# Attention scores: the products with the keys' low parts on 64 rows of the array, two neighbouring pieces side by side

## The chip, the cores and the metric

The kernel runs on one core of one Trainium2 chip. The time is in device microseconds (us) from one execution on the chip. The profile is of one such execution, with the starts of all instructions on each engine: PE is the matmul side of TensorE, PEld its weight loads, DVE is VectorE, ACT is ScalarE, POOL is GpSimd, SP issues DMAs.

## What is computed

One layer of a decoder trunk over 2048 tokens of width 1024. A combined input projection feeds three token mixers (trailing pooling, forgetting attention, a state-space layer); each is gated, lifted back to 1024, merged with sigmoid gates, projected and normalised. The change touches the attention alone, which has 8 heads of width 64:

```python
def fox_attention(q, k, v, f_logit):          # q, k, v: (1, 2048, 8, 64)
    logf = jax.nn.log_sigmoid(f_logit.astype(jnp.float32))
    fcum = jnp.cumsum(logf, axis=1)
    ...
    def one_block(args):                      # 128 queries at a time
        qi, fqi, bi = args
        scores = jnp.einsum('bqhd,bkhd->bhqk', qi, k, preferred_element_type=jnp.float32) * scale
        bias = jnp.transpose(fqi, (0, 2, 1))[..., None] - fk[:, :, None, :]
        q_pos = bi * Q_BLOCK + jnp.arange(Q_BLOCK)
        mask = key_pos[None, :] <= q_pos[:, None]
        logits = jnp.where(mask[None, None], scores + bias, -jnp.inf)
        p = jax.nn.softmax(logits, axis=-1)
        return jnp.einsum('bhqk,bkhd->bqhd', p, v.astype(jnp.float32))
```

Everything is in float32, and the kernel works with numbers split into a rounded high part and the remainder, the low part, so that a float32 product is made of several matmuls.

## The kernel before, in words

The program has three stages: the input projection with the pooling and state-space branches (to about 600 us), the attention stage `stage_attend` (about 600 to 1530 us), and the lift, merge and output projection. The change is in `stage_attend`, in what it writes for TensorE.

The attention stage goes through 8 heads, by a loop over four heads, one over three, and the last head written out by itself (`final`). In a head the 2048 queries are 16 tiles of 128 (`t`). The keys that tile t may see, (t+1) x 128 of them, are cut into pieces of up to 512 (`pieces`), so there are 1, 2, 3 or 4 pieces in tiles 0 to 3, 4 to 7, 8 to 11 and 12 to 15: 40 in a head. Pieces are numbered n through a head, and piece n is summed in the PSUM bank `s_ps[n % 3]`.

A head of 64 fills half of the array's 128 rows, and the kernel uses the other half for the split. `q_st` holds the high part of the scaled queries in rows 0 to 63 and their low part in rows 64 to 127. `k_hh` holds the high part of the keys in both halves, `k_ll` their low part in both halves. `q_tmp` holds, in rows 64 to 127, the high part of the scaled queries once more, from which the low part was formed. A piece takes two matmuls of 128 rows into the same bank: `q_st` with `k_hh` (L1572) and `q_st` with `k_ll` (L1573), which together give all four partial products. Each matmul has a weight load of its own (the stationary operand is the 128x128 tile of `q_st`).

The order on TensorE within a head is written out by hand. For each t: `queries` of tile t+1 (its first three pieces), a batch of `fill` matmuls, the fourth piece of tile t+1 if there is one, the products with the values of an earlier pair of tiles (`values`, L1598), and then `turn` of tile t, which transposes its weights by pieces (L1584), with some fill matmuls in between. The fill matmuls (L1628) belong to the gate projection: it has nothing to do with the attention and is spread over the stage by a plan of fixed counts (`fill_plan`), 128x512 matmuls one after another. At the start of a head the values are transposed by 16 matmuls of 64 rows (L1645, `vT` is 64 rows high).

The other engines in the stage: DVE subtracts the forget row and takes the maximum from `s_ps` (L1464) and then frees the bank (`s_free`); ACT takes the exponential (L1398) and the high part of the transposed weights (L1419), DVE their low part (L1543).

The loop that the diff replaces waits on TensorE for a free bank before a piece's first matmul, and counts `s_full` up with its second one.

Of the kernel before, what the change touches and what calls it, by code (L numbers as in the profile page):

```python
# [25 lines left out]
P = 128  # L26
# [8 lines left out]
HD = 64  # L35
# [32 lines left out]
def keep_warm(pe, ps, ident, n):  # L68


    for _ in range(n):
        pe.matmul(ps[:, 0:P], ident[:], ident[:], start=True, stop=True)
# [1059 lines left out]
S_PIECES = sum(-(-(t + 1) // 4) for t in range(Q_TILES))  # L1132
# [3 lines left out]
def stage_attend(nc, io, scr, kept, ident, mask, x_hi, x_lo, x_raw, gw_hi, gw_lo, gw_raw):  # L1136
# [4 lines left out]
    with ExitStack() as ctx:  # L1141
# [8 lines left out]
        k_hh = kept.k_hh  # L1150
# [3 lines left out]
        k_ll, q_st, q_tmp, vT, f_row = kept.k_ll, kept.q_st, kept.q_tmp, kept.vT, kept.f_row  # L1154
# [12 lines left out]
        s_ps = [ctx.enter_context(nc.psum_tensor(f"s_ps{i}", [P, BANK], F32)) for i in range(3)]  # L1167
# [20 lines left out]
        def pieces(t):  # L1188

            n0 = sum(-(-(a + 1) // 4) for a in range(t))  # L1190
            keys = (t + 1) * P
            return [(n0 + j, j * BANK, min(BANK, keys - j * BANK)) for j in range(-(-keys // BANK))]
# [5 lines left out]
        def pieces_to(t):  # L1198

            return pieces(t)[-1][0] + 1  # L1200
# [362 lines left out]

        @block.tensor
        def _(pe):
            def queries(at, t, part=slice(None)):

                for n, k0, keys in pieces(t)[part]:
                    if n >= 3:
                        pe.wait_ge(s_free, at(S_PIECES, n - 2))  # L1570
                    ps = s_ps[n % 3][:, 0:keys]
                    pe.matmul(ps, q_st[:, t * P:(t + 1) * P], k_hh[:, k0:k0 + keys], start=True, stop=False)  # L1572
                    last = pe.matmul(ps, q_st[:, t * P:(t + 1) * P], k_ll[:, k0:k0 + keys], start=False, stop=True)  # L1573
                    last.then_inc(s_full, 1)

            def turn(at, t, fill):

                pe.wait_ge(p_ready, at(Q_TILES, t + 1))
                for j, (n, k0, keys) in enumerate(pieces(t)):
                    if j:  # L1580
                        fill((t, j))
                    pe.wait_ge(t_lo, at(PT_USES, n + 1))
                    for a in range(keys // P):
                        last = pe.transpose(t_ps[n % 2][:, a * P:(a + 1) * P],  # L1584
                                            s_sb[t % 2][:, k0 + a * P:k0 + (a + 1) * P], ident[:])
                    last.then_inc(t_full, 1)

            def values(at, p, final):

                pe.wait_ge(t_lo, at(PT_USES, pieces_to(2 * p + 1) + 2))  # L1590
                if p:
                    pe.wait_ge(y_ready, at(9, p + (1 if final else 0)))
                last_key = 2 * p + 1
                for k in range(last_key + 1):

                    q = slice(P, 2 * P) if k == last_key else slice(0, 2 * P)
                    for j, pt in enumerate((pt_hi, pt_lo)):
                        mm = pe.matmul(o_ps[:, 0, q], v_st[:, k, :], pt[:, k, q], start=(k == 0 and j == 0),  # L1598
                                       stop=(k == last_key and j == 1))
                if p == 7 or (final and p == 0):  # L1600
                    pe.wait_ge(inv_ready, at(1, 2 if final and p else 1))
                    pe.sem_inc(passed)
                    mm = pe.transpose(o_ps[0:Q_TILES, 1, 0:P], row_inv[:, 0:Q_TILES], ident[:])
                mm.then_inc(o_full, 1)

            def head(at, phase, final=False):

                    filled = [0]

                    def fill(slot):  # L1610
                        for _ in range(fill_counts[slot]):
                            piece, r = divmod(filled[0], 3 * KT)
                            j, c = divmod(piece, NCH)

                            fresh = phase == 1 and j == 0
                            if fresh:
                                k, (w, x) = r // 3, ((gw_hi, x_lo), (gw_hi, x_hi), (gw_lo, x_hi))[r % 3]
                            else:
                                k, (w, x) = ((r, (gw_hi, x_lo)) if r < KT else
                                             ((r - KT) // 2, ((gw_hi, x_hi), (gw_lo, x_hi))[(r - KT) % 2]))  # L1620
                            filled[0] += 1
                            if r == 0:
                                if c == 0:
                                    pe.wait_ge(gw_split, at(G_TILES, j + 1))
                                pe.wait_ge(g_ready, at(G_TILES * NCH, piece + 1))
                            if fresh and r % 3 == 0:
                                pe.wait_ge(x2_split, c * KT + k + 1)
                            mm = pe.matmul(g_ps[c][:], w[j % 2][:, k, :], x[:, k, c * BANK:(c + 1) * BANK],  # L1628
                                           start=(r == 0), stop=(r == 3 * KT - 1))
                            if r == (3 * KT - 3 if fresh else KT - 1):  # L1630
                                mm.then_inc(x_lo_used, 1)
                            if r == 3 * KT - 1:
                                mm.then_inc(g_done, 1)

                    if phase == 0:
                        fill("start")
                    pe.wait_ge(kq_low, at(2, 2))
                    pe.wait_ge(q_hi, at(1, 1))
                    queries(at, 0)
                    pe.wait_ge(v_loaded, at(16, 16))  # L1640
                    pe.sem_inc(passed)
                    for b in range(2):
                        for t in range(8):
                            k = 8 * b + t
                            last = pe.transpose(t_ps[b][:, t * HD:(t + 1) * HD], vT[:, k * P:(k + 1) * P],  # L1645
                                                ident[0:HD, 0:HD])
                        last.then_inc(t_full, 1)
                    if phase == 1:
                        fill("start")
                    for t in range(Q_TILES):  # L1650

                        if t + 1 < Q_TILES:
                            queries(at, t + 1, slice(0, 3))
                        fill((t, 0))
                        if t + 1 < Q_TILES:
                            queries(at, t + 1, slice(3, 4))
                        if t % 2 == 0 and t >= 2:
                            values(at, t // 2 - 1, final)
                        turn(at, t, fill)
                    fill("end")  # L1660
                    values(at, 7, final)
                    fill("tail")

            pe.sem_inc(g_ready, NCH)  # L1664
            for phase in range(2):
                with pe.Fori(0, PHASE_HEADS - phase) as i:
                    head(lambda k, c: i * k + (c + phase * PHASE_HEADS * k), phase)
            head(lambda k, c: (HEADS - 1) * k + c, 1, True)
            pe.wait_ge(s_free, HEADS * S_PIECES)
            keep_warm(pe, s_ps[0], ident, WARM_END)  # L1670
# [563 lines left out]
```

## Time and profile before

| | |
|---|---|
| time before | 1897.28 us, median of 2 runs (1896.65 to 1897.91) |
| span of the profiled execution | 1897.9 us; the time of that execution is 1897.91 us, so nothing to speak of lies around the span |
| TensorE busy (PE) | 1880.5 us, 99% of the span, 10349 matmuls |
| weight loads (PEld) | 1611.9 us, 85% |
| DVE / ACT / POOL | 59% / 38% / 24% |
| granted TensorE clock, mean | 0.998 of full speed |

A matmul's row shows its start and a modelled end. Matmuls are pipelined: in a dense stream the rows overlap, and what a matmul costs is read from the distance between two starts, not from its duration. The same holds for weight loads, which run beside the matmul before.

### The profile page before, as it was taken

Reading aid. Unit: us, or ns where it says so; the run is one execution under the profiler, and the core shown is the slowest. Engines: PE = TensorE matmul, PEld = TensorE weight load, DVE = VectorE, ACT = ScalarE, POOL = GpSimd, SP = SyncE. Lnnn points to the kernel's source line nnn. Section 1 sums busy time; section 2 is a strip of 40 time slices with the busy share of each in tenths; the row PEclk is TensorE's granted clock in tenths of the full one; section 3 lists DMA queues with packets and bytes.
Section 4 is the critical chain, followed back from the end, with each engine's and each line's share of the span. In section 5 each row is a group of like instructions: output and inputs, shape, how many; then the busy total and the mean of one; then the engine's idle time right before and its main releaser. Section 6 shows DMA issues by size and latency. Waiting matters only on the chain. (4 is left out here: it accounts for less than half of the span.)

```text
span 1897.9 us, 30532 instructions
## 1 busy us (share of the span) xinstructions
PE 1880.5 (99%) x10349; PEld 1611.9 (85%) x10349; DVE 1123.9 (59%) x2370; ACT 720.4 (38%) x1105; POOL 450.8 (24%) x595
## 2 busy tenths in 40 slices
PE   9999999999999999999999999999999999999998
PEld 7888887888887888888888788888888889999997
DVE  5554225564235665746656675565656688766776
ACT  3121013111024565555545655555555542121111
POOL 2948920399000000010100001000010002223322
PEclk9999999999999999999999999999999999999999
DMA  7132235322432143161432714224152486666542
GB/s 197 67 101 89 88 111 186 80 89 89 151 128 100 63 128 85 45 158 57 126 82 68 228 51 133 77 77 131 49 153 74 157 294 199 189 180 183 166 133 89
DMA packets 111335, 230.22 MB, mean 121 GB/s; under 512 B 11544, under 2 KB 61320, under 8 KB 107640
## 3 DMA queue, kind: packets, MB, share of 16 engines
q1 hardware_dynamic: 96752, 168.69, 27.7%
q0 software_dynamic: 13920, 59.46, 11.9%
q10 hardware_dynamic: 576, 1.05, 0.2%
q8 instruction: 38, 0.62, 0.1%
q14 instruction: 49, 0.40, 0.1%
HBM read 159.29 MB, written 69.27 MB: 120 GB/s over the span
## 5 line engine op out<-in xcount | busy, mean ns | idle before, releaser
L1628 PE MATMUL g_ps<-x_hi,w_hi 128*128 128x512 f32 x768 | 305.9, 398 | 0.0
L1628 PE MATMUL g_ps<-x_hi,w_lo 128*128 128x512 f32 x768 | 305.6, 398 | 0.0
L1543 DVE TENSOR_TENSOR pt_lo<-t_ps,pt_hi 128x512 fp32r<-128x512 f32 (+2 forms) x320 | 193.2, 610 | 150.0 <-ACT pt_hi L1419 145.3
L1628 PE MATMUL g_ps<-x_lo,w_hi 128*128 128x512 f32 x768 | 231.7, 406 | 1.2 <-PEq L1664 1.2
L1419 ACT ACTIVATE pt_hi<-t_ps 128x512 fp32r<-128x512 f32 (+2 forms) x320 | 170.6, 533 | 154.8 <-PE t_ps L1584 149.2
L763 PE MATMUL tile_ps<-x_hi,w_hi 128*128 128x512 f32 x720 | 223.7, 392 | 0.1
L763 PE MATMUL tile_ps<-x_hi,w_lo 128*128 128x512 f32 x720 | 221.8, 389 | 0.0
L763 PE MATMUL tile_ps<-x_lo,w_hi 128*128 128x512 f32 x720 | 221.8, 389 | 0.0
L1306 POOL DMA_DIRECT2D mixT<-y_out x63 | 33.8, 536 | 678.5 <-DVE y_out L1487 601.0
L1584 PE MATMUL t_ps<-ident,s_sb 128*128 128x128 f32 x1088 | 173.1, 274 | 2.5 <-DVE v_st L1528 2.5
L1464 DVE CUSTOM_DVE_ANT_0 s_sb<-s_ps,f_row 128x512 f32<-128x512 f32 (+3 forms) x288 | 161.1, 597 | 15.0 <-PE s_ps L1573 15.0
L323 ACT ACTIVATE w_hi<-w_lo_raw 128x1024 fp32r<-128x1024 f32 x47 | 49.9, 1061 | 312.3 <-DMA w_lo_raw<-in_w_tiles 312.3
L1628 PEld LDWEIGHTS g_ps<-x_hi,w_lo 128*128 128x128 f32 x768 | 144.8, 189 | 25.3
L1628 PEld LDWEIGHTS g_ps<-x_hi,w_hi 128*128 128x128 f32 x768 | 145.1, 189 | 24.7
L1398 ACT ACTIVATE s_sb<-s_sb,neg_max 128x128 f32<-128x128 f32 (+15 forms) x128 | 153.3, 1198 | 24.7 <-DVE neg_max L1478 24.6
L1584 PEld LDWEIGHTS t_ps<-ident,s_sb 128*128 128x128 f32 x1088 | 131.9, 140 | 36.2 <-DVE v_st L1528 3.0
L763 PEld LDWEIGHTS tile_ps<-x_hi,w_hi 128*128 128x128 f32 x720 | 134.6, 188 | 29.4 <-issue 1.4
L763 PEld LDWEIGHTS tile_ps<-x_lo,w_hi 128*128 128x128 f32 x720 | 135.2, 188 | 28.2
L763 PEld LDWEIGHTS tile_ps<-x_hi,w_lo 128*128 128x128 f32 x720 | 135.2, 188 | 28.1
L1628 PEld LDWEIGHTS g_ps<-x_lo,w_hi 128*128 128x128 f32 x768 | 137.0, 190 | 23.3 <-PEq L1664 1.3
L2063 PE MATMUL u_ps<-y_hi,wu_hi 128*128 128x256 f32 x512 | 144.1, 281 | 0.8 <-PEq L1141 0.8
L2063 PE MATMUL u_ps<-y_lo,wu_hi 128*128 128x256 f32 x512 | 144.5, 282 | 0.0
(319 smaller groups left out, 3595.5 us busy)
## 6 DMA issues: line engine op xcount, KB each, us to landing
w_lo_raw<-in_w_tiles SPq DMA_DIRECT2D x95, 512.0 KB, 3.7
gateT<-g_out SPq DMA_DIRECT2D x96, 256.0 KB, 3.0
gate<-gateT SPq DMA_DIRECT2D x62, 384.0 KB, 4.7
qkvT<-zout SPq DMA_DIRECT2D x24, 512.0 KB, 3.2
x_lo_raw<-in_xT SPq DMA_DIRECT2D x20, 512.0 KB, 9.7
silT<-zout SPq DMA_DIRECT2D x16, 512.0 KB, 2.7
k_ll<-qkvT POOLq DMA_DIRECT2D x16, 512.0 KB, 7.3
q_st<-qkvT POOLq DMA_DIRECT2D x16, 512.0 KB, 9.2
```

Of the source, the lines that this page charges most:

```text
L323: act.activation(w_hi[par][:], w_raw[par][:], ACT.Copy).then_inc(w_split_hi, 1)
L763: last = pe.matmul(tile_ps[par][:, c * BANK:(c + 1) * BANK], w[par][:, k, :], x[:, k, c * BANK:(c + 1) * BANK], start=(k == 0 and j == 0), ...
L1306: pool.dma_start(scr["mixT"][bass.ds(row, HD), p * 2 * P:(p + 1) * 2 * P], y_out[p % 2]).then_inc(y_stored, 16)
L1398: act.activation(row, row, ACT.Exp, bias=neg_max[t % 2][:], accum_out=row_sum[:, t:t + 1]).then_inc(p_ready, 1)
L1419: act.activation(pt_hi[:, k0 // P:(k0 + keys) // P, (t % 2) * P:(t % 2 + 1) * P], t_ps[n % 2][:, 0:keys].rearrange("p (k q) -> p k q", q=P ...
L1464: return dve.tensor_tensor_reduce(s_sb[t % 2][:, k0 + a:k0 + b], s_ps[n % 3][:, a:b], f, 1.0, -3e38, ALU.subtract, ALU.max, mx[t % 2][:, c ...
L1543: dve.tensor_tensor(pt_lo[part], t_ps[n % 2][:, 0:keys].rearrange("p (k q) -> p k q", q=P), pt_hi[part].bitcast(F32), ALU.subtract).then_i ...
L1584: last = pe.transpose(t_ps[n % 2][:, a * P:(a + 1) * P], s_sb[t % 2][:, k0 + a * P:k0 + (a + 1) * P], ident[:])
L1628: mm = pe.matmul(g_ps[c][:], w[j % 2][:, k, :], x[:, k, c * BANK:(c + 1) * BANK], start=(r == 0), stop=(r == 3 * KT - 1))
L2063: mm = pe.matmul(u_ps[d % 2][:, n, :], w, y[:, k, :], start=(k == k0 and j == 0), stop=(k == k1 - 1 and j == 2))
```

## The change

In `queries`, two neighbouring pieces of a query tile are now taken together. Their two products with `k_hh` (128 rows each, into two banks) come first. The products with `k_ll` come after both, on 64 rows each: the first piece's with rows 0 to 63 of `q_st` and `k_ll`, the second piece's with rows 64 to 127 of `q_tmp` and `k_ll`, into the two banks. Both 64-row halves have the queries' high part as the stationary operand. So for a paired piece the product of the two low parts is left out, and the other three remain. A piece that has no neighbour in its call (the only one, the third, or the fourth) keeps its 128-row product with `k_ll`. In the last head nothing is paired. The counts of `s_full` stay at one for each piece.

```diff
-            def queries(at, t, part=slice(None)):
-
-                for n, k0, keys in pieces(t)[part]:
-                    if n >= 3:
-                        pe.wait_ge(s_free, at(S_PIECES, n - 2))
-                    ps = s_ps[n % 3][:, 0:keys]
-                    pe.matmul(ps, q_st[:, t * P:(t + 1) * P], k_hh[:, k0:k0 + keys], start=True, stop=False)
-                    last = pe.matmul(ps, q_st[:, t * P:(t + 1) * P], k_ll[:, k0:k0 + keys], start=False, stop=True)
-                    last.then_inc(s_full, 1)
+            def queries(at, t, part=slice(None), paired=True):
+
+                group = pieces(t)[part]
+                step = 2 if paired else 1
+                for i in range(0, len(group), step):
+                    some = group[i:i + step]
+                    for n, k0, keys in some:
+                        if n >= 3:
+                            pe.wait_ge(s_free, at(S_PIECES, n - 2))
+                        pe.matmul(s_ps[n % 3][:, 0:keys], q_st[:, t * P:(t + 1) * P], k_hh[:, k0:k0 + keys],
+                                  start=True, stop=False)
+                    for half, (n, k0, keys) in enumerate(some):
+                        rows = slice(half * HD, (half + 1) * HD) if len(some) == 2 else slice(0, P)
+                        q = q_tmp if half else q_st
+                        pe.matmul(s_ps[n % 3][:, 0:keys], q[rows, t * P:(t + 1) * P], k_ll[rows, k0:k0 + keys],
+                                  start=False, stop=True).then_inc(s_full, 1)
...
-                    queries(at, 0)
+                    queries(at, 0, paired=not final)
...
-                            queries(at, t + 1, slice(0, 3))
+                            queries(at, t + 1, slice(0, 3), not final)
                         fill((t, 0))
                         if t + 1 < Q_TILES:
-                            queries(at, t + 1, slice(3, 4))
+                            queries(at, t + 1, slice(3, 4), not final)
```

## Rows read from the trace of the kernel before

**Rows 1.** The page: busy time of the engines, and granted clock in 40 slices
```profile
PE 1880.5 (99%) x10349; PEld 1611.9 (85%) x10349; DVE 1123.9 (59%) x2370; ACT 720.4 (38%) x1105; POOL 450.8 (24%) x595
...
PEclk9999999999999999999999999999999999999999
```

**Rows 2.** Busy time by stretch, attention stage: us, PE, PEld, DVE, ACT, POOL, clock, DMA
```profile
600.00:1070.00 470.00, 469.14 (x2702) 403.19 (x2703) 289.69 (x799) 270.27 (x431) 32.97 (x60) 1.00 0.36 103
```

**Rows 3.** PE's waits, whole span: us in total, times, longest (its longest one)
```profile
PE t_ps L1584 <- DVE v_st L1528: 2.5, 1, 2.5
```

**Rows 4.** PE by form: score products of pieces of 512 and 128 keys
```profile
L1573 PE MATMUL s_ps<-k_ll,q_st 128*128 128x512 f32 x224 | 88.0, 393 | 0.0
...
L1573 PE MATMUL s_ps<-k_ll,q_st 128*128 128x128 f32 x32 | 8.8, 275 | 0.0
```

**Rows 5.** PE in order of time, two pieces of 512: start, us, instruction
```profile
863.17 0.48 PE L1572 MATMUL s_ps<-k_hh,q_st 128*128 128x512 f32 x1
863.49 0.39 PE L1573 MATMUL s_ps<-k_ll,q_st 128*128 128x512 f32 x1
863.72 0.40 PE L1572 MATMUL s_ps<-k_hh,q_st 128*128 128x512 f32 x1
863.95 0.40 PE L1573 MATMUL s_ps<-k_ll,q_st 128*128 128x512 f32 x1
864.19 0.84 PE L1628 MATMUL g_ps<-x_lo,w_hi 128*128 128x512 f32 x3
```

**Rows 6.** PE and PEld in order of time, from 128 rows to 64 rows
```profile
607.84 0.27 PE L1573 MATMUL s_ps<-k_ll,q_st 128*128 128x128 f32 x1
608.04 0.27 PE L1645 MATMUL t_ps<-ident,vT 64*128 64x64 f32 x1
...
607.78 0.19 PEld L1573 LDWEIGHTS s_ps<-k_ll,q_st 128*128 128x128 f32 x1
608.04 1.07 PEld L1645 LDWEIGHTS t_ps<-ident,vT 64*128 64x128 f32 x16
```

**Rows 7.** PE and PEld in order of time, from 64 rows back to 128
```profile
609.03 0.22 PE L1645 MATMUL t_ps<-ident,vT 64*128 64x64 f32 x1
609.18 0.39 PE L1572 MATMUL s_ps<-k_hh,q_st 128*128 128x256 f32 x1
609.40 0.28 PE L1573 MATMUL s_ps<-k_ll,q_st 128*128 128x256 f32 x1
...
609.17 0.19 PEld L1572 LDWEIGHTS s_ps<-k_hh,q_st 128*128 128x128 f32 x1
609.28 0.19 PEld L1573 LDWEIGHTS s_ps<-k_ll,q_st 128*128 128x128 f32 x1
```

**Rows 8.** PE and PEld in order of time, matmuls and transposes all on 128 rows
```profile
742.16 0.28 PE L1598 MATMUL o_ps<-pt_lo,v_st 128*128 128x256 f32 x1
742.28 0.22 PE L1598 MATMUL o_ps<-pt_hi,v_st 128*128 128x128 f32 x1
742.34 0.28 PE L1598 MATMUL o_ps<-pt_lo,v_st 128*128 128x128 f32 x1
742.46 0.62 PE L1584 MATMUL t_ps<-ident,s_sb 128*128 128x128 f32 x4
742.84 0.47 PE L1628 MATMUL g_ps<-x_hi,w_hi 128*128 128x512 f32 x1
...
742.28 0.19 PEld L1598 LDWEIGHTS o_ps<-pt_lo,v_st 128*128 128x128 f32 x1
742.42 0.42 PEld L1584 LDWEIGHTS t_ps<-ident,s_sb 128*128 128x128 f32 x4
742.81 0.19 PEld L1628 LDWEIGHTS g_ps<-x_hi,w_hi 128*128 128x128 f32 x1
742.92 0.19 PEld L1628 LDWEIGHTS g_ps<-x_hi,w_lo 128*128 128x128 f32 x1
```

**Rows 9.** DVE: its waits for scores, and its next step after Rows 5
```profile
DVE s_sb L1464 <- PE s_ps L1573: 42.6, 37, 8.1
...
864.41 0.68 DVE L1464 CUSTOM_DVE_ANT_0 s_sb<-s_ps,f_row 128x512 f32<-128x512 f32 x1
```

## The prediction

> **What bounds the kernel now.** I began with the page's busy times: PE is busy 99% of the span, at full granted clock in every slice, with DVE next at 59% [rows 1]. The change lies in the attention stage, so the second view is the busy time by stretch: of 470 us PE fills 469 [rows 2]. A busy PE may still hide waits, since ends are modelled, so the third view is the list of what PE waited for: in the whole span its longest entry is one wait of 2.5 us [rows 3]. The fill matmuls cover every other wait. So TensorE's own stream sets the time in this stage, and a change to it is priced by the distances between starts, not by durations or by waits. What PE gains or loses there moves the end by as much, because everything behind (the rest of the fill, the next head) stands in the same queue.
>
> The fourth view is PE in order of time around two neighbouring pieces of 512 [rows 5]. The first product's successor comes 0.32 us later, because transposes stood just before; after that the starts are 0.23 apart, the dense rate: a 512-key product costs 0.23 us although its row says 0.39. A 256-column product costs 0.12 and a 128-column one 0.06 where the loads are ahead [rows 8]; a 384-column one lies between, 0.18 (an estimate from 0.12 and 0.23).
>
> **What is removed.** A pair forms wherever a call of the scores has two neighbouring pieces: tiles 4 to 15, one pair each (the third and fourth pieces stay single), so 12 in a head and 84 in the seven heads that are paired. Second pieces have 128, 256 and 384 keys in tiles 4, 5 and 6 and 512 in the nine others. In each pair two 128-row products with the keys' low parts go (together 0.46 us for 512 and 512); the instructions are as many as before, two matmuls with two loads, now on 64 rows. In the whole kernel there are 224 such products of 512 and 32 of 128 [rows 4], as many of 256 and 384, 320 in all, of which 168 are touched. If the halves ran perfectly side by side and nothing else were lost, a pair would save the shorter product: 0.23, 0.18, 0.12 or 0.06, which is 9 x 0.23 + 0.36 = 2.43 us a head and 17 us in seven. That is the most that the change can bring: 0.9%, under the 2% that a measurement of this kernel can tell from no change.
>
> **What is added: two changes between 128 and 64 rows in each pair.** This is the cost that decides, and the trace of before has it, since the transposes of the values (L1645) use 64 rows, at the start of each head. I laid three places beside each other.
>
> Into 64 rows [rows 6]: the load of the 128-row product L1573 starts at 607.78 and takes 0.11 (the distance of two loads that wait for nothing else, [rows 7, 8]), so its 128 columns stream from 607.89 to 607.95. The first 64-row load starts only at 608.04, 0.09 to 0.10 after the stream has ended, and takes 0.06 (16 of them in 1.07 us: 15 distances and one row of 0.14). Dead time of the array: 0.16 us.
>
> Back to 128 rows [rows 7]: the last 64-row transpose starts at 609.03, its 64 columns are through by 609.06, the next load starts at 609.17, 0.11 after that, and takes 0.11 (the following load starts at 609.28). Dead time: 0.22 us. The product after it does not start until 609.40 for the same reason.
>
> Without a change of rows [rows 8]: the load of the first L1584 transpose starts at 742.42 while the matmul before it (load at 742.28, stream from 742.39 to 742.45) is still streaming, and the load of L1628 at 742.81 starts with the last transpose. These are also changes between products and transposes, and no load waits for the array to empty. So what waits in [rows 6, 7] is the change of rows, not the transpose. The pattern is the same at all eight heads, with a semaphore wait next to it (into 64 rows) or without one (back, in the first four heads).
>
> In a pair the product ahead is 512 columns long and has its own load behind it, so only the dead times count: 0.16 in, 0.22 out.
>
> **What the two 64-row products take.** The second one's load must follow the first one's, at the 0.06 distance of 64-row loads [rows 6], and may run while the first streams; then both stream together. So they take 0.06 + 0.23 for 512 and 512. That two 64-row products run side by side at all is shown by no row: in the trace of before 64-row work is in one half only. The bounds are 0.23 (no offset) and 0.46 (one after the other); I take side by side with the offset, because the two name different rows and different banks.
>
> The Trainium skill, "TensorE: Matmul & The Clock Gate", section "LDWEIGHTS (loading the stationary operand)", says that a load's time goes by its columns and that a load of few rows takes as long as one of 128. The rows differ: 64x128 loads stand 0.06 apart, 128x128 loads 0.11 [rows 6, 8]. By the page both loads of a pair would be 0.11 instead of 0.06, some 0.1 us more for a pair and some 8 us more in all.
>
> The same page, section "Part 3: Packing small matmuls", gives a second tile's start as about 4 ns after the first. No row here shows two tiles at once. By it the offset of 0.06 falls away, and the sum comes to 15 us.
>
> **The sum.** For a pair: dead 0.16, products, dead 0.22, less what is removed.
> - 512 with 512: 0.16 + 0.29 + 0.22 - 0.46 = +0.21 us, nine in a head.
> - 512 with 384: 0.16 + 0.24 + 0.22 - 0.41 = +0.21.
> - 512 with 256: 0.16 + 0.23 + 0.22 - 0.35 = +0.26.
> - 512 with 128: 0.16 + 0.23 + 0.22 - 0.29 = +0.32.
>
> A head: 9 x 0.21 + 0.79 = 2.68 us; seven heads: +18.8 us. The bounds of this case: without the offset the 512 pairs cost 0.15 and the 384 one 0.20, 2.13 a head, +15 us; with 128-row loads of 0.11 in both places 0.31, 0.31, 0.31 and 0.37, 3.78 a head, +26 us.
>
> **The waits.** The wait for a free bank of the second piece now stands ahead of the first piece's second product, and `s_full` of the first piece comes later by the second piece's first product and the dead time, some 0.5 us. Who waits for it is DVE. For [rows 5], DVE came to the first piece at 864.41, half a microsecond after it was ready, and it waited for scores only 37 times out of 320 pieces [rows 9]. Behind it stands a whole tile of fill and values before PE needs the tile's weights. I price this at nothing; without that cover it would cost up to 0.5 us in each pair, but the later PE itself adds 0.2 us of cover. No DMA, POOL or SP step is moved.
>
> The profiled execution's time and span are 1897.9 us, 0.6 above the median of the runs. 1897.9 + 18.8 = 1916.7, and against the median 1916.1: I say 1916 us, 1.0% slower, within 2%.
>
> **The rivals.**
>
> *One after the other.* If the two 64-row products do not overlap, nothing is saved and both dead times remain: 0.38 x 84 = +32 us, 1929 us. For it: no row shows two tiles at once. Against: they have different rows and banks. If in addition the second 64-row load waits for the first half to empty as in [rows 6], another 0.16 joins: 0.54 x 84 = +45 us, 1942 us, slower by over 2%. The point from which it decides is 2% / 84 = 0.45 us for a pair, more than the two dead times alone.
>
> *No dead time: faster.* If the waits of [rows 6, 7] belong to the transposes of 64 columns and not to the number of rows, the loads of the 64-row products hide behind the stream ahead as all others do. Then a pair gives 0.46 - 0.29 = 0.17 (0.17, 0.12, 0.06 in tiles 6, 5, 4), 1.88 a head, -13 us: 1884 us, and at best -17 us, 1880 us. For it: every other load in the stream is hidden. Against: transposes as such wait for nothing [rows 8]. The Trainium skill, "TensorEngine Tiling (Array Packing)", section "Key Properties", says that a change of tiling mode drains the engine, which speaks against this rival; the 0.16 and 0.22 us agree with it.
>
> *One change hidden.* If one of the two is hidden (the load into 64 rows goes into half of an array that the stream ahead still uses, or the load back follows each half as it empties), a pair costs 0.21 - 0.16 = +0.05 or 0.21 - 0.22 = -0.01: between -1 and +4 us, or with the smaller pieces up to +6, 1897 to 1904 us. For it: the two dead times differ, so they are not one fixed price. Against: neither is hidden in the eight places of before.
>
> **How the numbers follow.** Chances: my forecast 0.62 (1912 to 1924 us by its bounds); one after the other 0.13 (1929); the same with a third wait, or another cost over 0.45 us a pair, 0.06 (1942); one change hidden 0.10 (1897 to 1904); no dead time 0.09 (1880 to 1884). The forecast and the serial case hold 0.75; the upper half of the case with one change hidden brings 0.80: 1900 to 1931 us. Faster by over 2% is excluded by what is removed (17 us against 38), 0.01 for what I have not thought of; slower by over 2% is 0.06 and a little for mishaps, 0.07; within 2% the rest, 0.92.
>
> **What would show it.** In the trace of after, around a pair of 512: the two L1572-like products 0.23 apart; the 64-row load starting about 0.3 us after the start of the second of them and not with it; the two 64-row matmuls' loads 0.06 apart; the next 128-row load at least 0.1 after the second has streamed; from the first product's start to the next instruction's about 1.1 us instead of 0.92. If the next 128-row product follows at about 0.75 there is no dead time and I am wrong with the sign; at 1.3 the halves run one after the other. PE's waits should stay at a few microseconds; if scores or weights appear there with tens of microseconds, the later `s_full` was not free. The stage should be longer in seven heads and the last one unchanged.

## The result, and the profile after

The changed kernel takes 1912.84 us (median of 2 runs, 1912.49 to 1913.18) against 1897.28: 15.6 us more, a ratio of 1.0078 with a 95% interval of 1.0049 to 1.0108. Run again beside the kernel before it took 1913.03 us against 1897.27, a ratio of 1.0081 (1.0064 to 1.0097). It is slower, clear of noise, and within the 2%. The forecast was 1916 us. One of the ten executions of the kernel with the order alone, further down, took 10789.84 us, and its median and all that is worked out from it leave that one out.

One number ahead of the prediction is wrong. The later runs list time and span together, and a time lies 1.9 to 2.0 us above its span (1912.49 for a span of 1910.5). So the profiled execution of before, with a span of 1897.9, took some 1899.8 us (an estimate) and not 1897.91, about 2.5 us above the median. Where it lost them is told below; the forecast was made against the median and doesn't move.

The page of after: busy times of the engines, and clock in 40 slices.

```profile
PE 1894.2 (99%) x10349; PEld 1590.1 (83%) x10349; DVE 1125.4 (59%) x2370; ACT 721.0 (38%) x1105; POOL 451.5 (24%) x595
...
PEclk9999999999999999999999999999999999999999
```

It reads as before [rows 1]: as many matmuls, TensorE full, the clock at its full level. Only PEld is less busy, by 22 us, and that is no measure of waiting. Rows that lie on top of each other count once, as the two loads of each of 84 pairs do (15.4 us for either half); the doubled run below waits twice as often and has 1610.8. PE's wait in the attention stage, and DVE's wait for scores:

```profile
PE t_ps L1591 <- DVE v_st L1528: 1.4, 1, 1.4
...
DVE s_sb L1464 <- PE s_ps L1580: 46.4, 51, 7.8
```

PE's list of waits has no new entry [rows 3], so the time is not in semaphores. DVE waits 46.4 us for scores instead of 42.6 [rows 9], off the path. The score products by form (count, busy us, mean ns):

```profile
L1580 PE MATMUL s_ps<-k_ll,q_st 64*128 64x512 f32 x84 | 41.7, 497 | 0.0
L1580 PE MATMUL s_ps<-k_ll,q_tmp 64*128 64x512 f32 x63 | 31.1, 493 | 0.0
L1580 PE MATMUL s_ps<-k_ll,q_st 128*128 128x512 f32 x77 | 30.2, 392 | 0.0
```

These are the 84 pairs, 63 of them with 512 keys in both pieces, beside what is left on 128 rows [rows 4]. Now PE and PEld in order of time around one pair, the places to lay beside [rows 5 to 7]:

```profile
671.74 0.39 PE L1575 MATMUL s_ps<-k_hh,q_st 128*128 128x512 f32 x1
672.05 0.49 PE L1580 MATMUL s_ps<-k_ll,q_st 64*128 64x512 f32 x1
672.06 0.49 PE L1580 MATMUL s_ps<-k_ll,q_tmp 64*128 64x512 f32 x1
672.48 0.50 PE L1575 MATMUL s_ps<-k_hh,q_st 128*128 128x512 f32 x1
672.82 0.39 PE L1580 MATMUL s_ps<-k_ll,q_st 128*128 128x512 f32 x1
673.05 0.39 PE L1635 MATMUL g_ps<-x_hi,w_hi 128*128 128x512 f32 x1
...
672.05 0.18 PEld L1580 LDWEIGHTS s_ps<-k_ll,q_st 64*128 64x128 f32 x1 [0.35 <-issue]
672.06 0.18 PEld L1580 LDWEIGHTS s_ps<-k_ll,q_tmp 64*128 64x128 f32 x1
672.48 0.19 PEld L1575 LDWEIGHTS s_ps<-k_hh,q_st 128*128 128x128 f32 x1 [0.24 <-issue]
672.59 0.19 PEld L1580 LDWEIGHTS s_ps<-k_ll,q_st 128*128 128x128 f32 x1
```

The second product with the keys' high parts starts at 671.74. The first 64-row load is not at 671.74, where the load of the next product stands in a dense stream, but at 672.05, 0.31 later. The product takes 0.23 of that in a dense stream, so the load starts about 0.09 after the next product would have. No row names what it waits for in these 0.09 us; the text calls them the emptying of the array, as the prediction does. Both halves' loads and both products start together. Then the 128-row load waits till 672.48, and since nothing hid it, the product behind it starts only at 672.82, 0.34 instead of 0.23 later. "<-issue" beside the two waiting loads says that no semaphore held them.

Over the whole stage, the distance in us from the first transpose of the values in a head to that in the next, read from PE in order of time:

| heads | before | after | again | order, 128 rows | same half | doubled |
|---|---|---|---|---|---|---|
| 1 to 2 | 115.51 | 117.85 | 117.83 | 115.56 | 120.19 | 124.87 |
| 2 to 3 | 115.52 | 117.85 | 117.85 | 115.61 | 120.17 | 124.83 |
| 3 to 4 | 115.57 | 117.85 | 117.87 | 115.61 | 120.19 | 124.83 |
| 4 to 5 | 108.77 | 111.03 | 111.03 | 108.75 | 113.39 | 118.05 |
| 5 to 6 | 119.93 | 119.49 | 119.79 | 117.59 | 124.18 | 126.81 |
| 6 to 7 | 115.57 | 117.89 | 117.89 | 115.66 | 120.22 | 124.87 |
| 7 to 8 | 115.57 | 117.89 | 117.89 | 115.59 | 120.22 | 124.87 |
| 8 to the end of the stage | 116.77 | 116.76 | 116.78 | 116.76 | 116.78 | 116.77 |

(The last three columns are experiments below.) Every paired head is 2.3 us longer, 16.2 us for seven at the mean of the six undisturbed ones, and the last, unpaired one is unchanged. The fifth is out of line in the profile of before: 119.93 against 117.59 in the experiment with only the order changed. It is the head in which x is loaded anew, and PE waits once there for its next transposes. In that one execution it waited 2.54 us, and behind the wait the granted clock was 0.50, the 1.2 GHz level, from 1079.60 to 1082.90. The page's slices of 47 us don't show so short a stretch. The lines of before, then those of the order-only kernel, where the wait was 1.79 us and the clock stayed at its full level:

```profile
1078.31 0.33 PE L1584 MATMUL t_ps<-ident,s_sb 128*128 128x128 f32 x1 [2.54 <-DVE v_st L1528]
1079.06 3.22 PE L1628 MATMUL g_ps<-x_lo,w_hi 128*128 128x512 f32 x8
1079.60:1082.90 3.30, 3.30 (x9) 2.55 (x8) 1.31 (x8) 1.18 (x3) 0.00 (x0) 0.50 0.22 79
...
1077.60 0.33 PE L1591 MATMUL t_ps<-ident,s_sb 128*128 128x128 f32 x1 [1.79 <-DVE v_st L1528]
1078.35 1.98 PE L1635 MATMUL g_ps<-x_lo,w_hi 128*128 128x512 f32 x8
1078.40:1080.40 2.00, 2.00 (x11) 1.65 (x10) 1.77 (x12) 1.18 (x3) 0.00 (x0) 1.00 0.29 111
```

So 0.75 us went into the longer wait, and most of the rest into the lower clock (eight fill matmuls span 3.22 us instead of 1.98). That is about the 2.5 us by which this execution was above the median; the spans of the two profiles therefore differ by 12.6 us only, and the times by 15.6.

### The profile page after: what moved, and what is told of

Same layout as the page of the kernel before. It is cut to its first block and busy times, and to the rows that moved or that the text cites. A ratio compares the mean times of both kernels' runs of the same rounds, so it can differ in the third digit from the quotient of the medians.

```text
span 1910.5 us, 30532 instructions
## 1 busy us (share of the span) xinstructions
PE 1894.2 (99%) x10349; PEld 1590.1 (83%) x10349; DVE 1125.4 (59%) x2370; ACT 721.0 (38%) x1105; POOL 451.5 (24%) x595
```

## The experiments

The theory: when the number of rows changes, the next weight load waits until the array is empty and is then not hidden, once into 64 rows and once back, 0.38 us together for a visit (a stretch of 64-row products between two products of 128 rows); the halves run side by side and save at most 0.23. Rivals: the order and the later `s_full`; halves that don't run together; 64-row products that are slow by themselves; a price for each product and not for a visit.

**The changed kernel again.** No edit.

> The changed kernel once more, beside the kernel before on the same chip, for the interval and for the others of this call to stand against. All theories: 1913 us, ratio about 1.008. In the trace each paired head is about 2.3 us longer than in the kernel before, which is 16.3 us in seven heads; the first trace had 2.8 us of that missing at the fifth head, where fresh x is loaded. If that comes from the change, it is missing again; if it is chance of the DMAs, it may not be.

Measured: 1913.03 us, ratio 1.0081 (1.0064 to 1.0097). The fifth head is 119.79, near the first trace. Against the order-only run it is 2.2 us longer (1.9 in the first trace), about as every other head: what seemed missing at the fifth head was mostly the longer wait and the lower clock in the profile of before, not something given back by the change.

**The order alone.**

```diff
-                        rows = slice(half * HD, (half + 1) * HD) if len(some) == 2 else slice(0, P)
-                        q = q_tmp if half else q_st
+                        rows = slice(0, P)
+                        q = q_st
```

> The changed kernel's order (both products with the keys' high parts first, then both with the low parts), but all of them on 128 rows as before; nothing is left out of the result. Theory of the dead time (the array must be empty when the number of rows changes, some 0.16 us into 64 rows and 0.22 us back): no change of rows, so no cost, 1897 us, within 1 us. Rival, the order (the first piece is full half a microsecond later, DVE and the banks come later): 1905 us or more, up to the 1913 of the changed kernel.

Measured: 1898.18 us, ratio 1.0005 (0.9995 to 1.0015), heads within 0.1 us of before but for the fifth. The order of the four products, the earlier wait for a bank and the later `s_full` cost nothing that can be measured. That rival falls.

**Both 64-row products in the same half.**

```diff
-                        rows = slice(half * HD, (half + 1) * HD) if len(some) == 2 else slice(0, P)
-                        q = q_tmp if half else q_st
+                        rows = slice(0, HD) if len(some) == 2 else slice(0, P)
+                        q = q_st
```

> As the changed kernel, but the second 64-row product of a pair goes to the same half, rows 0 to 63 of the array, so the two can't run side by side; the product of the two low parts is left out of paired pieces as in the changed kernel. Theory of the dead time with halves side by side: the overlap is lost, 0.23 us in each of 77 pairs of 512 or 384 and less in the small ones, about 17 us more than the changed kernel, 1930 us. Rival, the halves never ran side by side: the same time as the changed kernel, 1913 us.

Measured: 1929.81 us, ratio 1.0169 (1.0152 to 1.0186), 16.8 us more than the changed kernel. So in the changed kernel the halves do run side by side. (The pairs with 512 or 384 keys in the second piece are 70 and not 77; all 84 add up to 17 us all the same.) Two stretches of PE in this run, from the second product with the high parts on:

```profile
633.82 0.40 PE L1575 MATMUL s_ps<-k_hh,q_st 128*128 128x512 f32 x1
634.15 0.50 PE L1580 MATMUL s_ps<-k_ll,q_st 64*128 64x512 f32 x1
...
634.49 0.39 PE L1580 MATMUL s_ps<-k_ll,q_st 64*128 64x512 f32 x1
634.81 0.73 PE L1635 MATMUL g_ps<-x_lo,w_hi 128*128 128x512 f32 x2
```

The distances are 0.33, 0.34 and 0.32 instead of 0.23, and one more of 0.34 behind (the last row spans 0.73 for two matmuls, of which the second reads 0.40): each is 0.09 to 0.11 too long, twice for the emptying and twice for the load that comes after it. The second product's 64-row load is hidden. With nothing saved, a visit costs 4.65 us a head / 12 = 0.39 us.

**Twice as many changes of rows.**

```diff
-                    for n, k0, keys in some:
+                    for half, (n, k0, keys) in enumerate(some):
                         if n >= 3:
                             pe.wait_ge(s_free, at(S_PIECES, n - 2))
                         pe.matmul(s_ps[n % 3][:, 0:keys], q_st[:, t * P:(t + 1) * P], k_hh[:, k0:k0 + keys],
                                   start=True, stop=False)
-                    for half, (n, k0, keys) in enumerate(some):
```

> As the changed kernel with the same 168 products of 64 rows, but in the order of before: each stands behind its own product of 128 rows, so there are four changes of rows in a pair instead of two, and no overlap. Theory of the dead time: 0.38 to 0.40 us for each of 168 visits to 64 rows, +64 to +67 us, 1961 to 1964 us. Rival, a 64-row product is slow by itself and the change of rows costs nothing: as the kernel with both in the same half, about 1930 us. Rival, only one of the two directions costs: about 1930 to 1945 us.

Measured: 1961.93 us, ratio 1.0338 (1.0320 to 1.0355): 64.7 us for 168 visits, 0.385 us each. The number of 64-row products is that of the experiment before, so it is the changes of rows that are paid. PE around one pair:

```profile
634.60 0.48 PE L1575 MATMUL s_ps<-k_hh,q_st 128*128 128x512 f32 x1
635.01 0.49 PE L1579 MATMUL s_ps<-k_ll,q_st 64*128 64x512 f32 x1
635.43 0.49 PE L1575 MATMUL s_ps<-k_hh,q_st 128*128 128x512 f32 x1
635.86 0.50 PE L1579 MATMUL s_ps<-k_ll,q_tmp 64*128 64x512 f32 x1
636.29 0.73 PE L1634 MATMUL g_ps<-x_lo,w_hi 128*128 128x512 f32 x2
```

Products that are 0.23 apart in [rows 5] are 0.41 to 0.43 apart when every one of them changes the rows: about 0.20 for one change, in either direction.

**The third piece in the same visit.**

```diff
-                step = 2 if paired else 1
+                step = 3 if paired else 1
...
-                        rows = slice(half * HD, (half + 1) * HD) if len(some) == 2 else slice(0, P)
-                        q = q_tmp if half else q_st
+                        rows = slice(half % 2 * HD, (half % 2 + 1) * HD) if len(some) > 1 else slice(0, P)
+                        q = q_tmp if half % 2 else q_st
```

> As the changed kernel, but in tiles 8 to 15 the third piece goes along: three products with the keys' high parts on 128 rows, then the low parts' products of the first two pieces side by side and the third's behind them on rows 0 to 63, all in one visit to 64 rows (the product of two low parts is left out of these pieces too). That is 56 more products of 64 rows and no more changes of rows. Theory that the price is paid once for a visit: the same as the changed kernel, 1913 us within 1 us, since the third product takes 0.23 us on 64 rows as on 128. Rival, every product of 64 rows pays: 56 times 0.2 to 0.4 us more, 1924 to 1935 us.

Measured: 1911.86 us, ratio 1.0069 (1.0054 to 1.0084), 1.2 us below the changed kernel's 1913.03, a little outside the 1 us, and from another set of runs. Far from the rival's 1924: 56 more 64-row products cost nothing. In the trace most of the gain is in tile 8, whose third piece has 128 keys: it takes 0.11 us less than in the changed kernel, and the other tiles 0.03 or less.

**One pair at the transposes of the values.**

```diff
-                    queries(at, 0)
+                    if final:
+                        queries(at, 0)
+                    else:
+                        both = pieces(0) + pieces(1)
+                        for t, (n, k0, keys) in enumerate(both):
+                            pe.matmul(s_ps[n % 3][:, 0:keys], q_st[:, t * P:(t + 1) * P], k_hh[:, k0:k0 + keys],
+                                      start=True, stop=False)
+                        for t, (n, k0, keys) in enumerate(both):
+                            rows, q = slice(t * HD, (t + 1) * HD), q_tmp if t else q_st
+                            pe.matmul(s_ps[n % 3][:, 0:keys], q[rows, t * P:(t + 1) * P], k_ll[rows, k0:k0 + keys],
+                                      start=False, stop=True).then_inc(s_full, 1)
...
-                        if t + 1 < Q_TILES:
+                        if t + 1 < Q_TILES and (t or final):
```

> The kernel before, with one pair in each of the first seven heads put where a visit to 64 rows takes place anyway: the low parts' products of tile 0 (128 keys) and tile 1 (256 keys) side by side just ahead of the 16 transposes of the values on 64 rows; the product of the two low parts is left out of these two pieces alone. Theory that the price is for a visit: no new visit, so the shorter product is saved, 0.06 to 0.11 us a head, 0.4 to 0.8 us in all: 1896.5 to 1896.9 us, below what the times can tell, but the distance from head to head in the trace should be 115.45 instead of 115.55 us. Rival, going from 64-row products to 64-row transposes empties the array as well: 0.1 to 0.3 us longer a head, 1898 to 1899 us.

Measured: 1898.14 us beside 1898.33, ratio 0.9999 (0.9990 to 1.0008). Without the two heads around the new x, the heads are 115.53, 115.51, 115.54, 115.51 and 115.34 us where before has 115.51, 115.52, 115.57, 115.57 and 115.57: between nothing and 0.2 shorter, so the gain of 0.1 us a head is neither shown nor excluded. The rival's longer heads are not there. This was the one version that could have beaten both kernels; it ties with the kernel before.

**Three side-by-side steps in a visit, and their partner on 128 rows.** The first kernel:

```diff
-                    for half, (n, k0, keys) in enumerate(some):
-                        rows = slice(half * HD, (half + 1) * HD) if len(some) == 2 else slice(0, P)
-                        q = q_tmp if half else q_st
-                        pe.matmul(s_ps[n % 3][:, 0:keys], q[rows, t * P:(t + 1) * P], k_ll[rows, k0:k0 + keys],
-                                  start=False, stop=True).then_inc(s_full, 1)
+                    for again in range(3 if len(some) == 2 else 1):
+                        for half, (n, k0, keys) in enumerate(some):
+                            rows = slice(half * HD, (half + 1) * HD) if len(some) == 2 else slice(0, P)
+                            q = q_tmp if half else q_st
+                            mm = pe.matmul(s_ps[n % 3][:, 0:keys], q[rows, t * P:(t + 1) * P], k_ll[rows, k0:k0 + keys],
+                                           start=False, stop=again == (2 if len(some) == 2 else 0))
+                            if again == (2 if len(some) == 2 else 0):
+                                mm.then_inc(s_full, 1)
```

> As the changed kernel, but each pair's two 64-row products are done three times over in the same visit, side by side each time, so the low parts are counted three times in paired pieces (and the product of the two low parts left out). Theory: one visit costs 0.39 us and each side-by-side step 0.23 us, whatever the number of steps: two more steps are 84 x 0.46 = 38 us more than the changed kernel, 1951 us; that is less than the same three products on 128 rows (1970 us), so a visit that holds more than about two side-by-side steps pays. Rival, products of 64 rows side by side are slowed when they follow each other (banks or loads): 1960 to 1990 us, no faster than on 128 rows.

The partner has `rows = slice(0, P)` and `q = q_st` in the same loop.

> The partner of the kernel that does the pair's 64-row products three times over: the same order and the same number of products, all on 128 rows (the low parts are counted three times in paired pieces). All theories: two more products of 128 rows for each piece of a pair, a head 2 x (9 x 0.46 + 0.41 + 0.35 + 0.29) = 10.4 us, seven heads 73 us more than the kernel before, 1970 us.

Measured: 1951.74 us, ratio 1.0279 (1.0263 to 1.0295), on 64 rows, and 1971.86 us, ratio 1.0387 (1.0371 to 1.0403), on 128. A step here is one pair of 64-row products side by side. With three steps in a visit the halves win by 20.1 us; with one they lose 14.9 (1913.03 against 1898.18, the order alone). A step side by side is thus worth (20.1 + 14.9) / 2 = 17.5 us, or 0.21 us in each of 84 pairs, and the even point lies at 1 + 14.9 / 17.5, about 1.85 steps (an estimate: no kernel with two steps was run). PE and PEld in the first kernel:

```profile
634.61 0.50 PE L1581 MATMUL s_ps<-k_ll,q_st 64*128 64x512 f32 x1
634.62 0.50 PE L1581 MATMUL s_ps<-k_ll,q_tmp 64*128 64x512 f32 x1
634.95 0.39 PE L1581 MATMUL s_ps<-k_ll,q_st 64*128 64x512 f32 x1
634.95 0.39 PE L1581 MATMUL s_ps<-k_ll,q_tmp 64*128 64x512 f32 x1
635.18 0.39 PE L1581 MATMUL s_ps<-k_ll,q_st 64*128 64x512 f32 x1
635.18 0.39 PE L1581 MATMUL s_ps<-k_ll,q_tmp 64*128 64x512 f32 x1
635.50 0.73 PE L1638 MATMUL g_ps<-x_lo,w_hi 128*128 128x512 f32 x2
...
634.61 0.18 PEld L1581 LDWEIGHTS s_ps<-k_ll,q_st 64*128 64x128 f32 x1 [0.36 <-issue]
634.61 0.18 PEld L1581 LDWEIGHTS s_ps<-k_ll,q_tmp 64*128 64x128 f32 x1
634.72 0.19 PEld L1581 LDWEIGHTS s_ps<-k_ll,q_st 64*128 64x128 f32 x1
634.72 0.19 PEld L1581 LDWEIGHTS s_ps<-k_ll,q_tmp 64*128 64x128 f32 x1
```

Within a visit the steps follow each other at the dense rate (634.95 to 635.18, 0.23), and each does two products. Only the first is longer (0.34), by its load: the next load of the same half starts 0.11 after it, so a 64-row load takes 0.11.

## Why the prediction was right, and where its sizes were off

The sign and the mechanism came as forecast, two dead times for each of 84 pairs that outweigh the overlap, and the time was near: 15.6 us against 18.8. By its steps:

- *What bounds the kernel, and the waits priced at nothing*: held. The order alone gave 1.0005, and PE's list of waits got no new entry.
- *The dead time, 0.38 us a visit*: measured 0.39 (same half) and 0.385 (doubled). The split was 0.16 in and 0.22 out; it is about 0.20 and 0.20, each some 0.09 of emptying and 0.11 of load. The term that was mis-sized is the load into 64 rows: 0.06 from the distance of the transposes' loads [rows 6], 0.11 in fact. That distance did not carry over to the loads of the score products. That the total came out within 0.01 is in part luck, since the way back was taken 0.02 too long.
- *The offset of 0.06 between the halves*: wrong. Loads and products of both halves start within 0.01 us of each other; there is no offset to speak of. This is the term that made the forecast 3 us too high: the overlap saves 2.34 us a head (same half less changed kernel), where 1.88 was taken and 2.43 was the most possible.
- In the 512 pair the way in was 0.04 too little, the way back 0.02 and the offset 0.06 too much: 0.17 by these figures instead of 0.21. The nine pairs of 512 cost 0.15 to 0.19 each in the first head, 0.18 in the mean.
- *The small second pieces*: 0.24, 0.29 and 0.22 for 128, 256 and 384 keys against 0.32, 0.26 and 0.21. The 128-key one was too dear because its product on 128 rows had been priced at 0.06, while the load of the next product made it cost 0.11 (the distance from L1598 to L1584 in [rows 8] shows the same).
- The rivals: halves one after the other is what the same-half run is (1929.81, forecast 1929), and the changed kernel is not it. No dead time, and one change hidden, are excluded by the 0.09 of emptying and the 0.11 of load at each change, and by the 0.20 for either direction in the doubled run.

The places at which the Trainium skill was named: its "TensorE: Matmul & The Clock Gate" says in "LDWEIGHTS (loading the stationary operand)" that a load's time goes by columns and not rows. The loads of the score products agree (0.11 for 64 rows as for 128), and the distance of 0.06 between the transposes' loads, which was set against it, was the wrong row to go by. Its "Part 3: Packing small matmuls" has the second tile start some 4 ns behind the first: the trace agrees, 0.01 us or less, and without the offset the prediction's sum came to 15 us, nearer to the 15.6. "TensorEngine Tiling (Array Packing)" has in "Key Properties" that a change of mode drains the engine: the trace agrees, with some 0.09 us of emptying and 0.11 of unhidden load for each change.

## What to carry to other kernels

Running two 64-row products side by side saves one product, but going from 128 rows to 64 and back cost 0.39 us here, against 0.23 us for a 512-column product: by the estimate above a visit has to hold two side-by-side steps before it pays, and with three it paid by 20 us. Before such a packing, count the steps between two changes of rows, and look in the trace for any place where the number of rows changes already: the start of the first weight load behind it shows the price. A price from a different kind of instruction (here the loads of 64-row transposes) can be off by half even where the sum comes out.

## What was not expected of the hardware

A 64-row load of the score products takes 0.11 us while the loads of the 64-row transposes stand 0.06 apart, both of 128 columns. The rows of the loads in the changed kernel (count, busy us, mean ns) show that the kind of instruction goes with it and not the number of rows:

```profile
L1652 PEld LDWEIGHTS t_ps<-ident,vT 64*128 64x128 f32 x128 | 8.5, 138 | 0.6
L1591 PEld LDWEIGHTS t_ps<-ident,s_sb 128*128 128x128 f32 x1088 | 131.8, 140 | 35.1 <-DVE pt_lo L1543 2.3 <-issue 2.1 <-DVE v_st L1528 1.8
L1580 PEld LDWEIGHTS s_ps<-k_ll,q_tmp 64*128 64x128 f32 x84 | 15.4, 183 | 0.0
L1580 PEld LDWEIGHTS s_ps<-k_ll,q_st 128*128 128x128 f32 x152 | 28.9, 190 | 2.8
```

Loads of transposes read 138 and 140 ns, on 64 rows and on 128; loads of products read 183 and 190. The difference of 0.05 us between the kinds is what the prediction missed, and the trace of before has it too. Why a transpose's load is shorter stays open.

Two 64-row loads into different halves run at the same time (both at 634.61, the next of each half at 634.72). And the fifth head, with its wait and at times the lower clock behind it, differs between executions by up to 2.8 us (117.59 to 120.44 us in kernels without paired pieces behind that point). That is enough to hide a sixth of this change in the spans of two profiles. The traces of the same-half kernel (a wait of 2.15 us) and of the one pair at the transposes (3.15 us) show a granted clock of 0.50 behind the wait as well.
